# Where the split weights begin: off a 64-byte boundary when they stand still, on it when they are moved

## The chip, the cores and the metric

The kernel is one program on one core of a Trainium2 chip. The metric is the device time of one execution in microseconds (us), taken as the median of the runs shown. TensorE's two clock levels are 1.2 and 2.4 GHz; the profile gives the granted clock as a share of the higher one.

## The reference, cut to what matters

One sequence of 256 tokens with 1024 features passes through two models in turn. The first block is a hybrid mixer (gated linear attention and retention on a projection `u @ w_in`, two branch projections, an output projection) and a mixture of 32 experts. The second block is an HGRN layer, a convolutional feed-forward network, a multi-head latent attention (MLA) layer and a second feed-forward network. What the change touches are the many products of activations and weights in float32:

```python
proj = u @ w_in                                # 1024 x 11280
y_a, y_b = o_gla @ w_br_gla, o_ret @ w_br_ret  # and w_out
u = h @ w_up                                   # the feed-forward network, twice: 1024 x 5632
...
return (jax.nn.silu(gate) * up) @ w_down       # 2816 x 1024
```

The router of the experts multiplies the normed activations with one small matrix of 1024 x 36 (`rw`).

## The kernel before

**Three products for one.** A float32 weight is split in two: `hi` is the weight rounded to the matmul's reduced float32 format, `lo` the rest. The activations are split in the same way (`XH`, `XL` and others). `three` (L599 to L606) adds three matmuls into one PSUM bank: hi with hi, hi with lo, lo with hi. Each matmul has an operand that stands (it is loaded into the array, `LDWEIGHTS`, 128 columns here) and one that is moved past it (64 to 512 columns). In the trace's names the moved operand is first: `bank<-XH,hi` moves `XH` past a standing `hi`, `bank<-hi,t` moves `hi` past standing activations.

**Units and places.** `sp_tile` (L543) brings a weight tile of 1 MB from HBM into one of two or three `raw` buffers. A tile is cut in two units of 128 x 1024 elements, `act_split` (L557, ScalarE) writes the unit's `hi`, `dve_split` (L568, VectorE) its `lo`, TensorE uses both and then frees the place with the semaphore `WU`. Units are numbered in the order of use; the first 121 (`N1`) belong to the first block's mixer and use four places in turn, the other 194 use six (`slot_of`):

```python
def slot_of(u):
    return u % 4 if u < N1 else (u - N1) % 6
```

Tiles that `halves_k` cuts are the ones whose weights are moved (the values, the output projections, all of MLA, the down projections); all others (`halves_c`, `parity`, `whole`) stand.

**Where the places lie.** Each of the first four has 4096 bytes in a row per partition; they follow buffers whose sizes are multiples of 64, from 16640 on, so all four, `hi` and `lo`, begin on a 64-byte boundary. So do the activations. The last two (numbers 4 and 5) lie at the end of memory:

```python
end2 = (top - 16384) // 32 * 32
```

With `top` at 229368 this is 212960, and that is 32 bytes past a 64-byte boundary.

**Which unit gets which place.** The HGRN layer has 40 units. The first feed-forward network begins with unit 40 of the second part, so its standing up units take places 2, 3 and 4, 5 by turns and its moved down units 0, 1. The second one begins with unit 128: its standing units take 0, 1 and 2, 3, its moved ones 4, 5. In all 201 units stand, 24 matmuls each: 89 in the first part, 112 in the second (16, 16, 25, 25, 15 and 15 on places 0 to 5). Of the 114 moved ones 34 have place 4 or 5, 20 of them down units of the second feed-forward network.

**Around it.** The four first pairs of places serve as buffers of expert weights between the two blocks (`where`). The experts' 192 weight loads of 1 MB come on SyncE's queue as their buffers come free. `rw` comes from HBM within the table `prm`, which is loaded at the start (L1251); VectorE multiplies it by a gain into its own place (L1500).

Of the kernel before, what the change touches and what calls it, by code (L numbers as in the profile page):

```python
# [8 lines left out]
F32R = mybir.dt.float32r  # L9
# [3 lines left out]
ALU = mybir.AluOpType  # L13
# [3 lines left out]
P = 128  # L17
# [11 lines left out]
FT = 22  # L29


PCOL = {}
_at = 0
for _name, _n in (("norm_mix_w", 8), ("norm_ffn_w", 8), ("norm_ffn_x", 8), ("norm_mix_2", 16), ("norm_ffn_2", 16), ("norm_fin", 8), ("gk_bias", 4), ("gla_norm", 2),
                  ("ret_norm", 16), ("hgrn_norm", 1), ("q_a", 2), ("kv_a", 2), ("lb", 8), ("conv_w", 264),
                  ("conv_b", 88), ("q_norm", 64), ("k_norm", 64), ("q_nope", 1), ("k_nope", 1), ("rbias", 36), ("rw", 288)):
    PCOL[_name] = _at
    _at += _n
# [154 lines left out]
def layout(nc, io, out, new, banks_ps):  # L193

    low, base, top = 1280, 16640, nc.sbuf_usable_end
    made = [0]

    def at(offset, shape, dt=F32, name="t"):
        made[0] += 1
        return nc.alloc_sbuf_tensor_at(f"{name}_{made[0]}", list(shape), dt, offset=offset)  # L200

    class Room:
# [11 lines left out]
        def new(self, shape, dt=F32, name="t"):  # L214
            return at(self.skip(int(np.prod(shape[1:])) * (1 if dt is U8 else 4)), shape, dt, name)

    fixed = Room(base, top)
# [5 lines left out]
    split_at = fixed.place  # L223
    hi = [fixed.new([P, 1024], F32R, "hi") for _ in range(4)]
    lo = [fixed.new([P, 1024], F32R, "lo") for _ in range(4)]
    prm, cst = fixed.new([P, NPRM], F32, "prm"), fixed.new([P, NCST], F32, "cst")
# [15 lines left out]
    def PR(name, i, n=1):  # L242
        return prm[:, PCOL[name] + i:PCOL[name] + i + n]
# [35 lines left out]
    def add(src, cut):  # L279
        x, y = src.shape[1], src.shape[2]  # L280
        dst = raw[raw_of(len(tiles))][:, 0:x * y].rearrange("p (x y) -> p x y", y=y)
        pieces = cut(dst)
        tiles.append((dst, src, len(units) + len(pieces) - 1))
        for v in pieces:
            units.append((len(tiles) - 1, v))

# [59 lines left out]
    def slot_of(u):  # L346
        return u % 4 if u < N1 else (u - N1) % 6

    def hi_of(u):
        x, y = units[u][1].shape[1], units[u][1].shape[2]  # L350
        return hi[slot_of(u)][:, 0:x * y].rearrange("p (x y) -> p x y", y=y)

    def lo_of(u):
        x, y = units[u][1].shape[1], units[u][1].shape[2]
        return lo[slot_of(u)][:, 0:x * y].rearrange("p (x y) -> p x y", y=y)

# [55 lines left out]
    where += [us_at + 8192 * i for i in (5, 6, 7)] + [gla_at, gla_at + 8192] + [us_at + 8192 * i for i in (0, 1)]  # L412
    where += [raw_at + 8192, raw_at] + [split_at + 8192 * i for i in (1, 3, 0, 2)] + [xh_at]
    W_RAW, W_HI, W_LO = (16, 15), (19, 17), (20, 18)
# [50 lines left out]

    m = Room(region, end2)
    OH2, OL2 = m.new([P, 8, T], F32R, "OH2"), m.new([P, 8, T], F32R, "OL2")
    q_, k_, c_ = m.new([P, 8, T]), m.new([P, 8, T]), m.new([P, 8 * T])
    E_, QE_, KE_ = m.new([P, 8 * T]), m.new([P, 8 * T]), m.new([P, 8 * T])
# [15 lines left out]
    Y = [[m.new([P, 2, T], F32) for _ in range(2)] for _ in range(2)]  # L485
    hd = [m.new([P, 2, T], F32) for _ in range(2)]
    DH, DL = [m.new([P, 2, T], F32R) for _ in range(2)], [m.new([P, 2, T], F32R) for _ in range(2)]
    us, rsb, diag = [m.new([P, 2, T], F32) for _ in range(2)], m.new([P, T], F32), m.new([P, 2, P], F32)
    sq_a, sq_d = m.new([P, 4, 256], F32), m.new([P, 4, 256], F32)

    m = Room(region, tr_end)
    oh_at = m.place
    OH3, OL3 = m.new([P, 8, T], F32R, "OH3"), m.new([P, 8, T], F32R, "OL3")
    xs5 = at(oh_at, [P, 2, D], F32, "xs5")
    cc, cn = at(oh_at + 8192, [P, 2, 512], F32, "cc"), at(oh_at + 12288, [P, 2, 512], F32, "cn")
    kr, krot = m.new([P, 2, 64]), m.new([P, 2, 64])
    CH, CL = m.new([P, 4, T], F32R), m.new([P, 4, T], F32R)
    qn = at(xh_at, [P, 8, T], F32, "qn")
    Kt, Qt, Vt = m.new([P, 2, 8, 192]), m.new([P, 2, 8, 192]), m.new([P, 2, 8, P])
# [9 lines left out]
    WH, WL, WU = new("w_hi_made"), new("w_lo_made"), new("w_unit_used")  # L509
    LD = {n: new(f"{n}_landed") for n in ("x", "prm", "cst", "msk", "gup", "pos", "dec", "wrow", "pos2", "out")}  # L510
    WS = [new(f"expert{i}_landed") for i in range(NS)]
# [10 lines left out]
    def build(pe, dve, act, sp, pool):  # L522
# [22 lines left out]
        def act_split(upto):  # L545
            while at_hi[0] < min(upto, len(units)):
                u = at_hi[0]
                at_hi[0] += 1
                t, v = units[u]
                act.wait_ge(*RAW[raw_of(t)].got(t))  # L550
                if u >= N1 + 6 or 4 <= u < N1:
                    act.wait_ge(*WU.got(u - (4 if u < N1 else 6)))
                elif u >= N1 + 4:
                    act.wait_ge(*MOE.pe.got("dn", NE - 1, 1))
                elif u >= N1:
                    act.wait_ge(*MOE.pe.got(*w_used(slot_end[W_HI[(u - N1) // 2]])))
                act.activation(hi_of(u), v, ACT.Copy).then_inc(*WH.inc(u))  # L557

        def dve_split(upto):
            while at_lo[0] < min(upto, len(units)):  # L560
                u = at_lo[0]
                at_lo[0] += 1
                t, v = units[u]
                dve.wait_ge(*RAW[raw_of(t)].got(t))
                dve.wait_ge(*WH.got(u))
                if N1 <= u < N1 + 4:
                    dve.wait_ge(*MOE.pe.got(*w_used(slot_end[W_LO[(u - N1) // 2]])))
                dve.tensor_tensor(lo_of(u), v, hi_of(u), ALU.subtract).then_inc(*WL.inc(u))  # L568
# [678 lines left out]
        def sp_before():  # L1247
# [189 lines left out]
        def dve_mixer():  # L1437
# [48 lines left out]
            for i in range(8):  # L1486
# [8 lines left out]
                t += 1  # L1495
            rwv = PR("rw", 0, 288).rearrange("p (k n) -> p k n", k=8)
            gain = PR("norm_ffn_w", 0, 8).rearrange("p (k n) -> p k n", n=1).to_broadcast([P, 8, 36])
            dve.wait_ge(*RET.act.got("RH", 3))
            dve.wait_ge(*RET.dve.got("RL", 3))
            dve.tensor_tensor(rw[:, :, :], rwv, gain, ALU.mult).then_inc(*ROUTE.dve.inc("rw"))  # L1500
            dve.memset(g8[:, :, :], -3e38).then_inc(*ROUTE.dve.inc("g8"))
# [1885 lines left out]
```

## Time and profile before

| what | value |
|---|---|
| median of 3 runs | 1529.06 us (1526.15 to 1529.07) |
| span of the profiled execution | 1525.7 us; what lies around the span is not in the trace, the three runs are 0.4 to 3.4 us above it |
| TensorE matmul, busy | 1396.1 us (92%) |
| VectorE, ScalarE busy | 866.2 us (57%), 681.1 us (45%) |
| mean granted clock | 0.969 |
| HBM | 369 MB read, 243 GB/s over the span |

Busy matmul time is no measure of use, since matmuls overlap: one that lasts 283 ns starts 120 ns after the one before it. What counts below is the distance from one start to the next, which the rows of the timeline give when the first and the last of a run of equal matmuls are taken with their count.

### The profile page before, as it was taken

What the parts mean: (1) busy time and instruction counts of PE and PEld (TensorE: products, weight loads), DVE (VectorE), ACT (ScalarE), POOL (GpSimd) and SP (SyncE); (2) the same over time, 40 slices, a digit from 0 to 9 for tenths busy, and PEclk for the clock granted to TensorE, in tenths of its full rate; (3) what the DMA queues carried; (4) which work ended last, traced back from release to release, by engine and by line L of the source; (5) the groups of instructions that cost most, each with busy time, mean ns of one, the idle gap of its engine ahead of it and who ended that gap; (6) DMA issues with size and microseconds to landing.
All of it is one profiled execution on the core that took longest, in us unless ns stands there. A gap on an engine that the chain in (4) does not pass through costs nothing.

```text
span 1525.7 us, 27442 instructions
## 1 busy us (share of the span) xinstructions
PE 1396.1 (92%) x11609; PEld 1196.4 (78%) x11609; DVE 866.2 (57%) x1558; ACT 681.1 (45%) x1185; POOL 13.2 (1%) x14
## 2 busy tenths in 40 slices
PE   7999999999989777778777799999999998999999
PEld 7999999999966434334434399899999987799998
DVE  6786463575522212111121378977987869788776
ACT  6544554644442111111111366566555568565554
POOL 1000000000000000000000010000000000000000
PEclk9999999999989998998888899999999999999999
DMA  7454354568799999999999754335565532546552
GB/s 242 146 168 157 117 176 130 178 230 323 300 399 425 426 425 423 426 426 427 425 427 426 308 165 139 111 111 194 175 208 172 167 108 79 191 149 211 192 169 82
DMA packets 170945, 372.04 MB, mean 244 GB/s; under 512 B 6960, under 2 KB 137136, under 8 KB 146240
## 3 DMA queue, kind: packets, MB, share of 16 engines
q1 hardware_dynamic: 170816, 370.21, 65.2%
q8 instruction: 95, 1.56, 0.4%
q14 instruction: 34, 0.28, 0.1%
HBM read 369.14 MB, written 1.05 MB: 243 GB/s over the span
## 4 chain that ended last, share of the span: by engine, by line
PE 62%; DMA 21%; DVE 9%; ACT 5%; issue 2%; SPq 0%; DVEq 0%; ACTq 0%
PE bank L604 16%; PE bank L606 16%; PE bank L605 16%; DMA wu<-in_expert_w_down_dram 11%; DMA wu<-in_expert_w_up_dram 9%; PE bank L1731 3%; DVE lo L568 3%; PE bank L1703 2%; ACT hi L557 2%; PE bank L835 2%; PE bank L1769 2%; PE bank L1783 1%; DMA raw<-in_w_in_dram 1%; PE bank L944 1%; PE bank L969 1%
## 5 line engine op out<-in xcount | busy, mean ns | idle before, releaser
L568 DVE TENSOR_TENSOR lo<-raw,hi 128x1024 fp32r<-128x1024 f32 (+2 forms) x315 | 376.2, 1216 | 167.4 <-ACT hi L557 166.6
L604 PE MATMUL bank<-XH,hi 128*128 128x256 f32 x1416 | 406.6, 287 | 5.6 <-DVE lo L568 2.8
L606 PE MATMUL bank<-XH,lo 128*128 128x256 f32 x1416 | 400.6, 283 | 0.0
L605 PE MATMUL bank<-XL,hi 128*128 128x256 f32 x1416 | 400.5, 283 | 0.0
L557 ACT ACTIVATE hi<-raw 128x1024 fp32r<-128x1024 f32 (+2 forms) x315 | 321.2, 1049 | 104.0 <-PE bank L606 71.4
L604 PEld LDWEIGHTS bank<-XH,hi 128*128 128x128 f32 x1416 | 271.5, 192 | 8.9 <-issue 5.7
L605 PEld LDWEIGHTS bank<-XL,hi 128*128 128x128 f32 x1416 | 271.5, 192 | 1.1
L606 PEld LDWEIGHTS bank<-XH,lo 128*128 128x128 f32 x1416 | 271.3, 192 | 0.0
L1731 PE MATMUL bank<-wu,xg 128*32 128x256 f32 x2048 | 170.8, 437 | 49.0 <-DMA wu<-in_expert_w_up_dram 44.6
L1731 PEld LDWEIGHTS bank<-wu,xg 128*32 128x32 f32 x2048 | 72.2, 121 | 122.7 <-DMA wu<-in_expert_w_up_dram 61.2
L1769 PE MATMUL bank<-wu,hidT 128*32 128x256 f32 x1024 | 74.2, 410 | 35.4 <-DMA wu<-in_expert_w_down_dram 24.9
L1883 DVE COPY hidT<-bank 128x128 f32<-128x128 f32 x32 | 9.3, 292 | 162.8 <-PE bank L1755 162.7
L1846 ACT ACTIVATE sg<-bank 64x256 f32<-64x256 f32 x32 | 12.0, 376 | 193.0 <-PE bank L1731 193.0
L604 PE MATMUL bank<-hi,XH 128*128 128x256 f32 (+1 forms) x304 | 88.3, 290 | 3.0 <-DVE lo L568 2.9
L1769 PEld LDWEIGHTS bank<-wu,hidT 128*32 128x32 f32 x1024 | 33.5, 116 | 70.9 <-DMA wu<-in_expert_w_down_dram 34.0
L605 PE MATMUL bank<-hi,XL 128*128 128x256 f32 (+1 forms) x304 | 85.8, 282 | 0.0
L606 PE MATMUL bank<-lo,XH 128*128 128x256 f32 (+1 forms) x304 | 85.7, 282 | 0.0
L604 PE MATMUL bank<-hi,t 128*128 128x512 f32 (+1 forms) x208 | 81.6, 392 | 1.4 <-issue 1.0
L605 PE MATMUL bank<-hi,t 128*128 128x512 f32 (+1 forms) x208 | 80.7, 388 | 0.0
L606 PE MATMUL bank<-lo,t 128*128 128x512 f32 (+1 forms) x208 | 80.7, 388 | 0.0
L1703 PEld LDWEIGHTS bank<-hq,uP 128*128 128x128 f32 x512 | 66.5, 210 | 15.2 <-issue 14.8
L1908 DVE TENSOR_TENSOR hid<-sg,bank 64x256 f32<-64x256 f32 x32 | 13.5, 423 | 111.8 <-ACT sg L1846 111.8
(387 smaller groups left out, 2181.2 us busy)
## 6 DMA issues: line engine op xcount, KB each, us to landing
wu<-in_expert_w_gate_dram SPq DMA_DIRECT2D x64, 1024.0 KB, 26.5
wu<-in_expert_w_up_dram SPq DMA_DIRECT2D x64, 1024.0 KB, 26.2
wu<-in_expert_w_down_dram SPq DMA_DIRECT2D x64, 1024.0 KB, 26.5
raw<-in_w_in_dram SPq DMA_DIRECT2D x44, 1024.0 KB, 5.0
raw<-in_ffn_w_up_dram SPq DMA_DIRECT2D x44, 1024.0 KB, 4.9
raw<-in_ffn_w_down_dram SPq DMA_DIRECT2D x22, 1024.0 KB, 4.9
raw<-in_hgrn_w_in_dram SPq DMA_DIRECT2D x16, 1024.0 KB, 5.3
raw<-in_w_branch_ret_dram SPq DMA_DIRECT2D x8, 1024.0 KB, 6.7
```

The lines of the kernel that those rows point to most:

```text
L557: act.activation(hi_of(u), v, ACT.Copy).then_inc(*WH.inc(u))
L568: dve.tensor_tensor(lo_of(u), v, hi_of(u), ALU.subtract).then_inc(*WL.inc(u))
L604: pe.matmul(dst, first[0], first[1], start=start, stop=False)
L605: pe.matmul(dst, second[0], second[1], start=False, stop=False)
L606: return pe.matmul(dst, third[0], third[1], start=False, stop=stop)
L835: done = pe.matmul(b.ap[:, g * P:(g + 1) * P], kl[:, c0:c0 + P], ql[:, c0:c0 + P], start=True, stop=True)
L944: pe.matmul(dst, vals(h, 0, v), S[:, h, 0:2, :].rearrange("p a i -> p (a i)"), start=True, stop=False)
L969: pe.matmul(b_[b][:, 0:T], zsel[:, 7 - h:135 - h], sq[:, j % 4, :], start=(j == 0), stop=(j == n - 1)).then_inc(*X.pe.inc("sum", j))
L1703: done = pe.matmul(b.ap[:, 64 * j:64 * j + 64], uP[:, i, d * P:(d + 1) * P], hq[r % 2][:, i, :, :].rearrange("p n c -> p (n c)"), start=(i ...
L1731: done = pe.matmul(b.ap[32 * j:32 * j + 32, 0:256], xg[r % 2][:, k, c0:c0 + CAP], w_view(n)[:, k % 4, 256 * (j % 2):256 * (j % 2) + 256], ...
L1769: done = pe.matmul(b.ap[32 * j:32 * j + 32, 0:256], hidT[e % 2][:, c % 2, c // 2, :], w_view(n)[:, c % 2, 256 * j:256 * j + 256], start=(c ...
L1783: pe.matmul(b.ap[:, :], sw[:, t_ * P:t_ * P + P], outp[:, 512 * j:512 * j + 512], start=True, stop=True).then_inc(*M.pe.inc("sum", p_, n))
```

## The change

The standing units get a place that begins off the 64-byte boundary, another distance for each of the six places; the moved units get one on it, and each place is 64 bytes longer (`PAD`). The places 4 and 5 move from 32 bytes past a boundary to a boundary plus their distance. Four of the activation pairs that stand while weights move (`OH2`/`OL2`, `DH`/`DL`, `OH3`/`OL3`, `CH`/`CL`) begin 32 bytes past a boundary. `rw` leaves the table `prm` and comes by a load of its own, which SyncE issues later.

```diff
+PAIR, PAD = 8192 + 256, 16
+SHIFT = (4, 12, 2, 1, 6, 14)
...
-                  ("conv_b", 88), ("q_norm", 64), ("k_norm", 64), ("q_nope", 1), ("k_nope", 1), ("rbias", 36), ("rw", 288)):
+                  ("conv_b", 88), ("q_norm", 64), ("k_norm", 64), ("q_nope", 1), ("k_nope", 1), ("rbias", 36)):
...
-    hi = [fixed.new([P, 1024], F32R, "hi") for _ in range(4)]
-    lo = [fixed.new([P, 1024], F32R, "lo") for _ in range(4)]
+    hi, lo = [], []
+    for made_ in (hi, lo):
+        for i in range(2):
+            pair = fixed.skip(PAIR)
+            made_ += [at(pair, [P, 1024 + PAD], F32R, "part"), at(pair + 4160, [P, 1024 + PAD], F32R, "part")]
...
-    end2 = (top - 16384) // 32 * 32
+    end2 = (top - 4 * 4160) // 64 * 64
     for i in range(2):
-        hi.append(at(end2 + 8192 * i, [P, 1024], F32R, "hi"))
-        lo.append(at(end2 + 8192 * i + 4096, [P, 1024], F32R, "lo"))
+        hi.append(at(end2 + 8320 * i, [P, 1024 + PAD], F32R, "hi"))
+        lo.append(at(end2 + 8320 * i + 4160, [P, 1024 + PAD], F32R, "lo"))
...
-            units.append((len(tiles) - 1, v))
+            units.append((len(tiles) - 1, v, 0 if cut is halves_k else 1))
...
+    def part_of(place, u):
+
+        x, y = units[u][1].shape[1], units[u][1].shape[2]
+        o = SHIFT[slot_of(u)] * units[u][2]
+        return place[slot_of(u)][:, o:o + x * y].rearrange("p (x y) -> p x y", y=y)
...
-    where += [raw_at + 8192, raw_at] + [split_at + 8192 * i for i in (1, 3, 0, 2)] + [xh_at]
+    where += [raw_at + 8192, raw_at] + [split_at + PAIR * i for i in (1, 3, 0, 2)] + [xh_at]
...
     m = Room(region, end2)
+    m.skip(32)
     OH2, OL2 = m.new([P, 8, T], F32R, "OH2"), m.new([P, 8, T], F32R, "OL2")
+    m.skip(32)
...
+    m.skip(32)
     DH, DL = [m.new([P, 2, T], F32R) for _ in range(2)], [m.new([P, 2, T], F32R) for _ in range(2)]
+    m.skip(32)
...
+    m.skip(32)
     oh_at = m.place
     OH3, OL3 = m.new([P, 8, T], F32R, "OH3"), m.new([P, 8, T], F32R, "OL3")
+    m.skip(32)
...
+    m.skip(32)
     CH, CL = m.new([P, 4, T], F32R), m.new([P, 4, T], F32R)
+    m.skip(32)
...
             sp.wait_ge(*RET.dve.got("RL", 3))
+            sp.dma_start(rw[:, :, :], io["rw"].rearrange("p (k n) -> p k n", k=8)).then_inc(*LD["rw"].inc(by=16))
             for n in range(1, 8):
...
-            rwv = PR("rw", 0, 288).rearrange("p (k n) -> p k n", k=8)
...
-            dve.tensor_tensor(rw[:, :, :], rwv, gain, ALU.mult).then_inc(*ROUTE.dve.inc("rw"))
+            dve.wait_ge(*LD["rw"].got())
+            dve.tensor_tensor(rw[:, :, :], rw[:, :, :], gain, ALU.mult).then_inc(*ROUTE.dve.inc("rw"))
```

`SHIFT` counts elements of four bytes: 16, 48, 8, 4, 24 and 56 bytes.

## Rows read from the trace of the kernel before

**Rows 1.** The page: busy time; the costliest matmul group: count, busy, mean ns, idle before.
```profile
PE 1396.1 (92%) x11609; PEld 1196.4 (78%) x11609; DVE 866.2 (57%) x1558; ACT 681.1 (45%) x1185; POOL 13.2 (1%) x14
...
L604 PE MATMUL bank<-XH,hi 128*128 128x256 f32 x1416 | 406.6, 287 | 5.6 <-DVE lo L568 2.8
```
**Rows 2.** The page, chain that ended last, by engine.
```profile
PE 62%; DMA 21%; DVE 9%; ACT 5%; issue 2%; SPq 0%; DVEq 0%; ACTq 0%
```
**Rows 3.** Windows by stage: stretch, length, busy us by engine, granted clock, DMA.
```profile
20.00:397.00 377.00, 373.87 (x3019) 369.62 (x3018) 232.24 (x336) 186.76 (x268) 0.00 (x0) 1.00 0.54 179
...
440.00:867.00 427.00, 336.60 (x3648) 184.47 (x3647) 77.42 (x185) 69.17 (x227) 0.00 (x0) 0.90 1.01 422
867.00:1047.00 180.00, 169.97 (x1370) 164.42 (x1371) 146.07 (x263) 113.89 (x180) 6.18 (x3) 0.99 0.41 134
1047.00:1230.00 183.00, 182.43 (x1314) 172.30 (x1313) 150.45 (x232) 104.35 (x140) 1.80 (x1) 1.00 0.53 174
1230.00:1331.00 101.00, 93.10 (x564) 81.23 (x563) 79.79 (x248) 70.30 (x163) 0.00 (x0) 1.00 0.42 135
1331.00:1525.70 194.70, 190.49 (x1338) 177.76 (x1336) 152.69 (x222) 105.25 (x146) 0.00 (x0) 1.00 0.48 160
```
**Rows 4.** Chain in order of time, first feed-forward network, 1057 to 1092 us.
```profile
by line: PE bank L604 33.5%; PE bank L605 33.4%; PE bank L606 33.1%
```
**Rows 5.** Timeline, TensorE, second feed-forward network, places 0 to 3: start, length.
```profile
1382.56 0.28 PE L606 MATMUL bank<-XH,lo 128*128 128x256 f32 x1
...
1391.20 0.28 PE L606 MATMUL bank<-XH,lo 128*128 128x256 f32 x1
```
**Rows 6.** Timeline, TensorE, first feed-forward network, places 4 and 5.
```profile
1064.76 0.28 PE L606 MATMUL bank<-XH,lo 128*128 128x256 f32 x1
...
1068.96 0.28 PE L606 MATMUL bank<-XH,lo 128*128 128x256 f32 x1
```
**Rows 7.** Timeline, TensorE, MLA, 64 columns moved, places 0 and 1.
```profile
1251.60 0.28 PE L604 MATMUL bank<-hi,XH 128*128 128x64 f32 x1
...
1254.17 0.28 PE L606 MATMUL bank<-lo,XH 128*128 128x64 f32 x1
```
**Rows 8.** Timeline, TensorE, first network's down units, moved, places 0 and 1.
```profile
1071.18 0.39 PE L604 MATMUL bank<-hi,t 128*128 128x512 f32 x1
...
1075.26 0.39 PE L604 MATMUL bank<-hi,t 128*128 128x512 f32 x1
```
**Rows 9.** Timeline, TensorE, second network's down units, moved, places 4 and 5.
```profile
1409.12 0.39 PE L604 MATMUL bank<-hi,t 128*128 128x512 f32 x1
...
1413.32 0.40 PE L604 MATMUL bank<-hi,t 128*128 128x512 f32 x1
```
**Rows 10.** Timeline, TensorE, MLA, 256 columns moved, places 4 and 5.
```profile
1243.02 0.28 PE L604 MATMUL bank<-hi,XH 128*128 128x256 f32 x1
...
1245.50 0.28 PE L604 MATMUL bank<-hi,XH 128*128 128x256 f32 x1
```
**Rows 11.** Lines by shape, VectorE: 1057 to 1228 us, then 1338 to 1511 us.
```profile
L568 DVE TENSOR_TENSOR lo<-raw,hi 128x1024 fp32r<-128x1024 f32 x59 | 71.0, 1222 | 11.2 <-ACT hi L557 11.2
...
L568 DVE TENSOR_TENSOR lo<-raw,hi 128x1024 fp32r<-128x1024 f32 x61 | 73.7, 1223 | 14.8 <-ACT hi L557 14.8
```
**Rows 12.** DMA, 0 to 30 us: GB/s in 40 slices; issues, KB each, us to landing.
```profile
GB/s 0 0 82 158 415 415 423 392 349 349 430 374 107 168 388 388 388 447 410 453 418 351 386 388 356 94 201 355 386 400 40 0 0 0 0 0 0 100 296 378
...
prm<-in_prm_dram SPq DMA_DIRECT2D x1, 452.5 KB, 7.3
```
**Rows 13.** Chain in order of time, the start: start, us, what.
```profile
11.56 7.90 DMA raw<-in_w_in_dram
```
**Rows 14.** Window as in rows 3; SyncE's timeline; L1500: ns, first and last start.
```profile
340.00:360.00 20.00, 20.00 (x169) 20.00 (x168) 9.27 (x11) 8.12 (x10) 0.00 (x0) 1.00 1.02 373
...
335.73 0.37 SPq L543 DMA_DIRECT2D raw<-in_w_branch_ret_dram  x1
...
L1500 DVE TENSOR_TENSOR rw<-prm x1: 451/451/451, 397.8 to 397.8; 128x288 f32<-128x288 f32 x1
```

More of the change, by code:

```diff
@@ L347, in slot_of @@
         return u % 4 if u < N1 else (u - N1) % 6
+    def part_of(place, u):
+        x, y = units[u][1].shape[1], units[u][1].shape[2]
+        o = SHIFT[slot_of(u)] * units[u][2]
+        return place[slot_of(u)][:, o:o + x * y].rearrange("p (x y) -> p x y", y=y)
     def hi_of(u):
-        x, y = units[u][1].shape[1], units[u][1].shape[2]
-        return hi[slot_of(u)][:, 0:x * y].rearrange("p (x y) -> p x y", y=y)
+        return part_of(hi, u)
     def lo_of(u):
-        x, y = units[u][1].shape[1], units[u][1].shape[2]
-        return lo[slot_of(u)][:, 0:x * y].rearrange("p (x y) -> p x y", y=y)
+        return part_of(lo, u)
     m = Room(region, top)
@@ L509, in layout @@
     WH, WL, WU = new("w_hi_made"), new("w_lo_made"), new("w_unit_used")
-    LD = {n: new(f"{n}_landed") for n in ("x", "prm", "cst", "msk", "gup", "pos", "dec", "wrow", "pos2", "out")}
+    LD = {n: new(f"{n}_landed") for n in ("x", "prm", "cst", "msk", "gup", "pos", "dec", "rw", "wrow", "pos2", "out")}
     WS = [new(f"expert{i}_landed") for i in range(NS)]
@@ L548, in act_split @@
                 at_hi[0] += 1
-                t, v = units[u]
+                t, v, _ = units[u]
                 act.wait_ge(*RAW[raw_of(t)].got(t))
@@ L562, in dve_split @@
                 at_lo[0] += 1
-                t, v = units[u]
+                t, v, _ = units[u]
                 dve.wait_ge(*RAW[raw_of(t)].got(t))
@@ L3368 @@
              "q_nope": columns(g["mla_q_norm_2"][:, 0:P]), "k_nope": columns(g["mla_k_norm_2"][:, 0:P]),
-             "rbias": row(rbias), "rw": rw}
+             "rbias": row(rbias)}
     arrays = {n: np.ascontiguousarray(g[n]) for n in INS}
     arrays["prm"] = np.ascontiguousarray(np.concatenate([parts[n] for n in PCOL], 1))
+    arrays["rw"] = np.ascontiguousarray(rw)
     arrays["prm2"] = np.ascontiguousarray(row(g["norm_final_w"]))
```

## The prediction

> **What bounds the kernel now.** I read the page first: TensorE is busy 92% of the span [rows 1], and the chain that ended last is TensorE for 62% and DMA for 21% [rows 2]. The windows by stage show where each holds [rows 3]. From 440 to 867 us the DMA queues are full (1.01 busy, 422 GB/s): the experts' weights set that stage, and a faster matmul in it is worth nothing. From 20 to 397 us TensorE is busy 373.9 of 377.0 us, in the two feed-forward networks 182.4 of 183.0 and 190.5 of 194.7; in HGRN and MLA it idles some 10 and 8 us. In the first network the chain consists of L604 to L606 alone [rows 4]. So the split matmuls set the time outside the experts, and what one of them takes is read from the distance between starts, not from the 287 ns that it lasts [rows 1].
>
> The timeline then shows that the place does matter now. In the second feed-forward network the weights stand on places 0 to 3, on a boundary: 72 starts cover 8.64 us, 120.0 ns each [rows 5]. In the first one, where they stand on places 4 and 5, 32 bytes past a boundary, 36 starts cover 4.20 us: 116.7 ns [rows 6]. Same shape, same moved `XH`, full clock in both. When the weights are moved the sign turns: 512 columns from a boundary, 18 starts in 4.08 us, 226.7 ns [rows 8]; from 32 bytes past it, 18 in 4.20 us, 233.3 ns [rows 9]. At 256 moved columns the displaced one is at 21 starts in 2.48 us, 118.1 ns, under the 120.0 again [rows 10]. With 64 moved columns, where the moved side can hardly be the limit, 23 starts take 2.57 us, 111.7 ns [rows 7]: the nearest row to what loading 128 columns takes when nothing is in its way.
>
> **The change part by part.** Only 0 and 32 bytes are in the trace; none of the six new distances is. I bound a standing matmul of 256 columns by 111.7 ns from below [rows 7] and from above by what the worst displaced read in the trace adds, 6.6 ns [rows 8, 9], to 120.0: 126.6 ns. Between them I go by the nearest place: 16, 48 and 24 bytes are at least 16 from a boundary and count as the displaced row, 116.7, a gain of 3.3 ns on a place that was on the boundary; 8, 4 and 56 bytes are within 8 bytes of one and count as half way, 118.35, a gain of 1.65.
>
> - First part, 89 standing units of 24 matmuls (the group of 1416 matmuls of L604 is 177 of all 201 units [rows 1], the branch projections the other 24). Places 0 and 1 (16, 48 bytes): 45 units, 1080 matmuls, 3.56 us. Places 2 and 3 (8, 4): 44 units, 1056 matmuls, 1.74 us. All of it lies on the path, since TensorE has 3 us of idle time in 377 [rows 3], and the experts' stage behind it begins when these matmuls free its buffers: 5.3 us.
> - Feed-forward networks: 22 units on places 0 and 1, 528 matmuls, 1.74 us; 42 on 2 and 3, 1008 matmuls, 1.66 us; 12 on place 4 go from 32 to 24 bytes, nothing; 12 on place 5 go from 116.7 to 118.35, 288 matmuls, a loss of 0.48 us. Sum 2.9 us, all on the path [rows 4].
> - HGRN: 10, 8, 3 and 3 units in the same order: 0.79 + 0.32 - 0.12 = 1.0 us, of which I take half, as TensorE waits there for others [rows 3]: 0.5 us.
> - Moved weights back on the boundary: 20 down units of the second network, 12 matmuls each, 240 times 6.6 ns [rows 8, 9]: 1.6 us. Of the other 14, eight with 256 columns lose 1.9 ns [rows 5, 10], 192 matmuls, 0.4 us, four with 512 gain 0.3 us, two with 384 are left out: nothing.
> - Activations that now stand 32 bytes past a boundary while weights are moved from one: not in the trace at 512 columns. Bounds: a gain of 8.3 ns (120.0 less 111.7) and a loss of 6.6; I take the 3.3 of the standing weights [rows 5, 6]. `DH`, `DL`: 44 units of 12, 528 matmuls, 1.7 us. `OH2`, and MLA's `CH` and `OH3`: 384 matmuls, 1.3 us, half of it on the path, 0.6 us.
> - The start: `prm` is 144 KB shorter of 452.5 [rows 12]. It is ahead of the weight tile whose landing holds the chain at 11.56 us for 7.90 us [rows 13], in a queue that moves about 400 GB/s there [rows 12]: 0.4 us.
> - `rw`'s own load goes out at about 335 us, ahead of a 1 MB tile [rows 14], in a stretch where DMA is 1.02 busy and TensorE still 20.0 of 20.0. That tile comes 0.4 us later; the raw buffers and units made ahead hide it. VectorE's new wait is 60 us behind the issue (397.8 against 335.7) and waits for nothing; were it late, the last splits of that part would queue behind it. Cost 0; without the cover 0.4 us.
> - VectorE and ScalarE write and read the displaced places. The split takes 1222 ns in the network with places 4 and 5 among the standing ones and 1223 ns in the other [rows 11]: 0. At 4 or 8 bytes this is not shown; VectorE has 32 us of slack in 183 [rows 3], about half a microsecond on each of the 59 splits.
>
> Sum: 5.3 + 2.9 + 0.5 + 1.6 + 1.7 + 0.6 + 0.4 = 13.0 us. The profiled execution's span of 1525.7 us becomes 1512.7; the median of the runs shown, 1529.06 us, becomes 1516.
>
> The Trainium skill has a rule against this change: "TensorE: Matmul & The Clock Gate", section "Step-by-step: what each phase is for", says that TensorE reads the moved and the standing operand through two independent ports, so that loading the next weights takes nothing from the running matmul. By that rule every place is alike, rows 5 and 6 would show one distance, and the change is worth the 0.4 us of the start, 1528.7 us. The trace disagrees at 32 bytes, 120.0 against 116.7 ns.
>
> **The rivals.**
> - *Every place off the boundary frees the load.* If the 120.0 ns comes from both streams beginning alike, any displacement could end it, down to 111.7 ns. For it: on the boundary the distance is the same 120.0 through all 72 starts. Against it: 32 bytes, as far off as one can be, gave 3.3 ns of 8.3. First part 2136 times 8.3 ns, 17.7 us; networks 1536 times 8.3 and 576 times 5.0, 15.6 us; HGRN half of 4.3; `DH` 4.4; the other activations 1.6; the moved ones and the start 2.0: 43 us, 1486 us. VectorE would still fit (150 us busy in what is then some 170 [rows 3]).
> - *The gain shrinks evenly with the distance.* 16 and 48 bytes are worth half, 24 three quarters, 8 and 56 a quarter, 4 an eighth of 3.3 ns: first part 2.5 us, networks 0.6 with places 4 and 5 at a loss, HGRN 0.1, the rest unchanged 4.3 (1.6 + 1.7 + 0.6 + 0.4), in all 7 us: 1522 us. Two rows of distances can't tell this from my sum.
> - *The other side: places that are no multiple of 16 bytes cost more than the boundary.* 8, 4, 24 and 56 bytes, places 2 to 5. For it: at 512 columns a displaced read costs 6.6 ns [rows 8, 9]. Against it: that read is the moved one, and 32 is a multiple of 16. At 6.6 ns over 120.0: 1056 and 1008 matmuls, 13.6 us, 576 on places 4 and 5 that lose 9.9, 5.7 us, half of HGRN's 2.7, together 20.7 us, less 5.7 us from places 0 and 1 and the 4.3 us: slower by 10.7 us, 1540 us. With a price of 2.8 ns per matmul it comes out even (2808 matmuls and 2.1 us lost on places 4 and 5 against 10.0 us); from 3.9 ns on it is slower by 0.2%. The Trainium skill, "SBUF — State Buffer", section "Door 1: The DMA port swizzle", names lines of 16 bytes and a penalty for each new line; by it these four places read 33 lines for 128 columns where the others read 32. No row here has such a place.
> - *The place of a standing weight does nothing* and the rows differ for another reason, such as the stage: 1528.7 us. Against it: places 4 and 5 have their 116.7 ns right behind the 120.0 of places 2 and 3 in the same network.
>
> **How the numbers follow.** 0.2% is 3 us, about what a measurement of this kernel can tell from no change. My sum, with what lies around it (1509 to 1519 us): 0.42. The even shrinking: 0.24. Freed wholly or for the most part: 0.10. Places off 16 bytes cost more: 0.17, of which 0.12 beyond 1532 us and 0.05 about even. Nothing: 0.07. Faster 0.42 + 0.24 + 0.10 = 0.76; same 0.05 + 0.07 = 0.12; slower 0.12. The range reaches down about half way to the freed case, 1500 us, and up to no change, 1529 us, which leaves out about 0.05 below and 0.13 above.
>
> **What would show it.** In the timeline of the changed kernel each place has stretches of its own: starts at 116 to 117 ns in the retention branch (now 120.0 throughout) and for places 0 and 1 in the second network; 118 to 119 ns for places 2, 3 and 5; down units at 226.7 ns or less in both networks. The networks should take 183.0 and 194.7 us less some 2 and 4 us, the first part 377 less 5; the experts' stage should keep its length and begin earlier. Wrong would make it: starts over 120 ns on places 2 to 5; down units at 233 ns with `DH` off the boundary; splits longer than 1222 ns; a gap of TensorE behind L1500.

## The result, and the profile after

The changed kernel takes 1525.37 us (median of 11 runs, 1522.67 to 1527.27) against 1529.06 us (11 runs, 1526.15 to 1531.45): a ratio of 0.9974, 95% interval 0.9965 to 0.9984. That is 3.7 us faster, where 13 were forecast. The profiled execution has a span of 1522.9 us.

The windows by stage of the changed kernel, same columns as [rows 3]:

```profile
20.00:397.00 377.00, 371.49 (x3019) 366.69 (x3018) 233.10 (x338) 187.79 (x269) 0.00 (x0) 1.00 0.54 180
...
867.00:1047.00 180.00, 170.55 (x1390) 165.62 (x1390) 147.20 (x268) 112.72 (x181) 7.99 (x4) 0.99 0.41 131
1047.00:1230.00 183.00, 182.58 (x1296) 170.64 (x1295) 149.94 (x226) 104.88 (x139) 0.00 (x0) 1.00 0.53 174
...
1331.00:1522.90 191.90, 187.72 (x1326) 174.98 (x1326) 150.74 (x219) 103.88 (x144) 0.00 (x0) 1.00 0.48 160
```

The first line is a first warning: the same 3019 matmuls start in 377 us, with 2.4 us less busy time. The first feed-forward network did not become shorter: from its first to its last split matmul it takes 189.4 us, before 188.2. The second one, to the end of the program, takes 192.9 us, before 194.1. From the first matmul of HGRN to the end it is 652.2 us against 652.6; what was gained lies ahead of HGRN.

**What each place shows.** In the retention branch units of 24 matmuls follow each other without a pause, so the distance between the first matmuls of two units, divided by 24, is what one takes. The timeline of TensorE (start, length; places 1, 2, 3, 0 and 1 in turn):

```profile
360.10 0.28 PE L620 MATMUL bank<-RH,part 128*128 128x256 f32 x1
...
362.97 0.28 PE L620 MATMUL bank<-RH,part 128*128 128x256 f32 x1
...
365.76 0.28 PE L620 MATMUL bank<-RH,part 128*128 128x256 f32 x1
...
368.60 0.28 PE L620 MATMUL bank<-RH,part 128*128 128x256 f32 x1
...
371.44 0.28 PE L620 MATMUL bank<-RH,part 128*128 128x256 f32 x1
```

Place 1 (48 bytes) 2.87 us, 119.6 ns; place 2 (8 bytes) 2.79, 116.3; place 3 (4 bytes) 2.84, 118.3; place 0 (16 bytes) 2.84, 118.3. Before it was 120.0 for all four, as in [rows 5]. In the first network place 4 (24 bytes) shows 117.9 ns and place 5 (56 bytes) 119.8, where both had 116.7 [rows 6].

**The moved down units.** The rows that answer to [rows 8], 18 starts in the first network, moved from the boundary past `DH` 32 bytes off it:

```profile
1101.69 0.40 PE L620 MATMUL bank<-part,t 128*128 128x512 f32 x1
...
1105.89 0.40 PE L620 MATMUL bank<-part,t 128*128 128x512 f32 x1
```

and those that answer to [rows 9], the second network:

```profile
1389.38 0.40 PE L620 MATMUL bank<-hi,t 128*128 128x512 f32 x1
...
1393.59 0.39 PE L620 MATMUL bank<-hi,t 128*128 128x512 f32 x1
```

4.20 us are 233.3 ns, before 226.7; 4.21 us are 233.9, before 233.3. The one got worse by all that a displaced read costs, the other got nothing.

**Where a faster matmul waits.** The chain of the changed kernel around 50 us (start, us, what):

```profile
39.78 5.76 DMA raw<-in_w_in_dram
...
50.27 0.95 ACT part L573
...
51.25 1.24 DVE part L584
...
52.62 0.55 PE bank L620
```

and TensorE's timeline there:

```profile
49.72 0.28 PE L622 MATMUL bank<-part,XH 128*128 128x256 f32 x1
52.62 0.55 PE L620 MATMUL bank<-part,XH 128*128 128x256 f32 x1 [2.62 <-DVE part L584]
52.97 0.41 PE L621 MATMUL bank<-part,XL 128*128 128x256 f32 x1
...
55.32 0.41 PE L620 MATMUL bank<-part,XH 128*128 128x256 f32 x1
```

A weight tile's landing and its splits set when TensorE goes on: 52.62 us, before 52.53. It came to that point 0.4 us earlier (49.72, before 50.16) and stood still for it. Then the matmuls from 52.97 to 55.32 us start 213 ns apart: the granted clock between 50 and 55 us is 0.72 on average, before 1.00, so for some 13 matmuls it is the lower of the two levels. Before, the pause was 2.37 us between starts and the clock stayed; here it was 2.90 us and it fell. The slow matmuls cost 1.1 us (12 times 95 ns), more than the 0.4 us that had been won.

That the longer pause made the clock fall is not shown. At the same point of the program the pause was 2.85 us in experiment 7, and the clock stayed; in experiment 11, whose matmuls up to there are those of the kernel before, it was 2.25 us, and 17 matmuls at 213 ns followed a little later. The windows of the two, first experiment 7, then 11 (granted clock 1.00 and 0.76):

```profile
50.00:55.00 5.00, 2.48 (x21) 2.51 (x22) 3.85 (x8) 3.17 (x4) 0.00 (x0) 1.00 0.23 57
...
55.00:60.00 5.00, 5.00 (x36) 5.00 (x36) 3.98 (x5) 0.98 (x2) 0.00 (x0) 0.76 0.54 171
```

So the 1.1 us is what this execution lost there; that the change causes it is not shown.

### The profile page after: what moved, and what is told of

Read it like the earlier page. It is cut to its first block, busy times and chain, and to the rows that moved or that the text cites. A ratio compares the mean times of both kernels' runs of the same rounds, so it can differ in the third digit from the quotient of the medians.

```text
span 1522.9 us, 27444 instructions
## 1 busy us (share of the span) xinstructions
PE 1390.4 (91%) x11609; PEld 1186.9 (78%) x11609; DVE 866.0 (57%) x1558; ACT 681.6 (45%) x1185; POOL 13.2 (1%) x14
## 4 chain that ended last, share of the span: by engine, by line
PE 59%; DMA 23%; DVE 10%; ACT 5%; issue 2%; SPq 1%; DVEq 0%; ACTq 0%
DMA wu<-in_expert_w_down_dram 18%; PE bank L620 16%; PE bank L622 16%; PE bank L621 16%; DMA wu<-in_expert_w_up_dram 4%; PE bank L1748 2%; DVE part L584 2%; PE bank L1720 2%; PE bank L1786 2%; PE bank L851 1%; ACT part L573 1%; DMA raw<-in_w_in_dram 1%; DVE lo L584 1%; DVE t L923 1%; PE bank L960 1%
## 5 line engine op out<-in xcount | busy, mean ns | idle before, releaser
L584 DVE TENSOR_TENSOR part<-raw,part 128x1024 fp32r<-128x1024 f32 x251 | 300.4, 1217 | 154.8 <-ACT part L573 153.9
L620 PE MATMUL bank<-XH,part 128*128 128x256 f32 x1176 | 335.6, 285 | 5.8 <-DVE part L584 2.0
L621 PE MATMUL bank<-XL,part 128*128 128x256 f32 x1176 | 330.2, 281 | 0.0
L622 PE MATMUL bank<-XH,part 128*128 128x256 f32 x1176 | 330.2, 281 | 0.0
L573 ACT ACTIVATE part<-raw 128x1024 fp32r<-128x1024 f32 x251 | 256.6, 1052 | 94.6 <-PE bank L622 56.1
L620 PEld LDWEIGHTS bank<-XH,part 128*128 128x128 f32 x1176 | 221.6, 188 | 9.1 <-issue 5.0
L621 PEld LDWEIGHTS bank<-XL,part 128*128 128x128 f32 x1176 | 221.5, 188 | 1.1
L622 PEld LDWEIGHTS bank<-XH,part 128*128 128x128 f32 x1176 | 221.5, 188 | 0.0
L584 DVE TENSOR_TENSOR lo<-raw,hi 128x1024 fp32r<-128x1024 f32 (+1 forms) x64 | 76.3, 1213 | 13.5 <-ACT hi L573 13.3
L620 PE MATMUL bank<-part,XH 128*128 128x256 f32 (+1 forms) x256 | 74.8, 292 | 3.2 <-DVE part L584 3.2
L622 PE MATMUL bank<-part,XH 128*128 128x256 f32 (+1 forms) x256 | 72.4, 283 | 0.0
L621 PE MATMUL bank<-part,XL 128*128 128x256 f32 (+1 forms) x256 | 72.4, 283 | 0.0
L573 ACT ACTIVATE hi<-raw 128x1024 fp32r<-128x1024 f32 (+1 forms) x64 | 64.9, 1043 | 11.0 <-PE bank L622 11.0
```

Source lines behind the costliest of these rows:

```text
L620: pe.matmul(dst, first[0], first[1], start=start, stop=False)
L621: pe.matmul(dst, second[0], second[1], start=False, stop=False)
L622: return pe.matmul(dst, third[0], third[1], start=False, stop=stop)
```

## The experiments

"By starts" means below: for each kind of unit and place the mean distance between starts in the trace, against that of the kernel before, times the number of matmuls, summed. "Bytes" are counted from a multiple of 256 bytes, for a reason that the second experiment gives; the changed kernel's standing units have 16, 112, 8 and 68 bytes on places 0 to 3, and on places 4 and 5 `hi` at 216 and 120 and `lo` at 24 and 184. In the kernel before places 0 to 3 are at 0 and places 4 and 5 at 224. `DH` is at 0 before and at 32 in the changed kernel.

Experiments 1 to 4 and 9 start from the changed kernel, 5 to 8, 10 and 11 from the kernel before, 12 from the ninth. Numbers 6, 7, 8 and 10 also have `rw`'s own load.

| kernel | median us | before beside it | ratio, 95% interval | by starts, us |
|---|---|---|---|---|
| the change | 1525.37 | 1529.06 | 0.9974 (0.9965 to 0.9984) | -4.9 |
| 1 activations on a boundary | 1523.96 | 1528.77 | 0.9972 (0.9963 to 0.9982) | -6.3 |
| 2 distances zero | 1527.44 | 1528.77 | 0.9992 (0.9983 to 1.0002) | -4.1 |
| 3 all 8 bytes | 1522.69 | 1528.77 | 0.9967 (0.9954 to 0.9980) | -11.1 |
| 5 `XH` displaced | 1529.61 | 1529.04 | 1.0004 (0.9991 to 1.0016) | +0.3 |
| 8 all moved ones displaced | 1530.30 | 1529.04 | 1.0012 (0.9998 to 1.0025) | -0.3 |
| 9 all 8 bytes, places 256 apart | 1514.88 | 1529.42 | 0.9905 (0.9892 to 0.9919) | -18.8 |
| 10 all 192 bytes | 1520.12 | 1529.42 | 0.9949 (0.9930 to 0.9967) | -11.4 |
| 11 `DH` alone | 1530.87 | 1529.42 | 1.0004 (0.9993 to 1.0015) | +1.7 |
| 12 second part alone | 1521.58 | 1529.22 | 0.9945 (0.9925 to 0.9965) | -9.8 |

Numbers 4, 6 and 7 were run once, for their traces: 1524.79, 1524.27 and 1522.92 us.

**1. The activations back on a boundary.**

```diff
-    m.skip(32)
     DH, DL = [m.new([P, 2, T], F32R) for _ in range(2)], [m.new([P, 2, T], F32R) for _ in range(2)]
-    m.skip(32)
```

(the same for `OH2`, `OH3` and `CH`)

> The changed kernel with the four activation pairs (OH2, DH, OH3, CH and their partners) back on a 64-byte boundary; the six places as changed. Theory A (a moved weight of 512 columns is fastest when it and the standing activations begin alike; the 32 bytes given to DH are the loss): down units go from 233.5 and 233.9 ns to 226.7 in both networks, 528 x 7 ns = 3.7 us less, MLA 0.2 us less, 1521.5 us. Rival (the places themselves, now 4160 bytes apart, hold the moved units at 233): down units stay at 233 to 234 ns and the time at 1525.4 us.

First network, 18 starts across places 0 and 1:

```profile
1103.71 0.39 PE L612 MATMUL bank<-part,t 128*128 128x512 f32 x1
...
1106.43 0.40 PE L612 MATMUL bank<-part,t 128*128 128x512 f32 x1
...
1107.82 0.39 PE L612 MATMUL bank<-part,t 128*128 128x512 f32 x1
```

The first twelve, place 0, take 2.72 us, 226.7 ns; the next six, place 1, 1.39 us, 231.7. In the second network places 4 and 5 stay at 234.0 and 232.2 ns. By starts the down units gain 1.4 us. The medians differ by 1.4 too, but each kernel beside its own runs of the kernel before gives 0.9972 and 0.9974, so the times don't show this gain. Both theories are half right: `DH` costs place 0 its 6.6 ns, and places 1, 4 and 5 do not have 226.7 although they begin on a 64-byte boundary.

**2. All distances zero.**

```diff
-SHIFT = (4, 12, 2, 1, 6, 14)
+SHIFT = (0, 0, 0, 0, 0, 0)
```

> The changed kernel with all six distances zero, so every place begins on a 64-byte boundary also when it stands, but 4160 bytes (65 times 64) after its neighbour and not 4096. Theory A (only the distance from a 64-byte boundary counts): standing units at 120.0 ns on all six places, down units at 233.5, 1531 us. Rival (where the place lies beyond 64 bytes counts too, as the moved units of the first part suggest, which went from 120.0 to 118.0-119.1 ns though they stayed on a boundary): standing units at 118 to 119 ns on the places that moved by an odd multiple of 64, and a time of 1526 us or less.

The retention branch shows 2.88 us a unit on places 0 and 2 (119.9 ns) and 2.83 on places 1 and 3 (117.9). All four begin on a 64-byte boundary; 1 and 3 begin 64 bytes past a multiple of 128. So 64 bytes is not the unit in which to count. The time hardly differs from that of the kernel before, 0.9992.

**3. All places 8 bytes past a boundary**, activations on it.

```diff
+SHIFT = (2, 2, 2, 2, 2, 2)
```

> All six places stand 8 bytes past a boundary, the distance of place 2, which shows 116.3 ns; the activation pairs on a boundary. Theory A (the distance decides, whatever the place): 116.3 ns on every place; against the changed kernel 4.0 us less in the first part, 5.2 us less in the second and 3.7 us less in the down units, 1512.5 us. Rival (place 2 is fast for where it lies, not for its 8 bytes): places 0, 1, 3, 4, 5 stay at 118 to 120 ns, only the down units gain, 1521.5 us.

Places 2, 3 and 0 in the retention branch, by the starts of their first matmuls:

```profile
349.95 0.28 PE L612 MATMUL bank<-RH,part 128*128 128x256 f32 x1
...
352.72 0.28 PE L612 MATMUL bank<-RH,part 128*128 128x256 f32 x1
...
355.56 0.28 PE L612 MATMUL bank<-RH,part 128*128 128x256 f32 x1
...
358.34 0.28 PE L612 MATMUL bank<-RH,part 128*128 128x256 f32 x1
```

2.77 us (115.4 ns) on place 2, 2.84 (118.3) on place 3, 2.78 (115.8) on place 0: neither theory. The places whose base is a multiple of 128 gain 4.5 ns, the others 1.7. Places 4 and 5, whose bases differ by 128 within 256 bytes, show 116.2 and 118.4.

**4. The six distances permuted.**

```diff
-SHIFT = (4, 12, 2, 1, 6, 14)
+SHIFT = (2, 1, 4, 12, 14, 6)
```

> The same six distances on other places: 8, 4, 16, 48, 56 and 24 bytes on places 0 to 5. Theory A (the distance decides): places 0 to 5 at 116.3, 118.4, 118.4, 119.6, 119.8 and 117.9 ns, each distance taking its duration with it; 0.7 us over the changed kernel. Rival (where the place lies decides): places 0 to 5 keep 118.4, 119.6, 116.3, 118.4, 117.9, 119.8 ns.

Retention branch, places 0 to 3: 116.4, 118.4, 118.2 and 119.5 ns; in the networks places 4 and 5 119.3 and 118.2. Each distance took its duration with it, the rival falls. The permutation kept each distance on a place of the same kind (0 or 64 bytes), so it says nothing against the second experiment.

**5. The moved operand displaced instead.** If only the distance between the two operands counted, `XH` 8 bytes early would do what weights 8 bytes late do.

```diff
-    XH, XL = fixed.new([P, 8, T], F32R, "XH"), fixed.new([P, 8, T], F32R, "XL")
+    fixed.skip(256)
+    XH, XL = [off(fixed.skip(8192) - 8, [P, 8, T], "X") for _ in range(2)]
...
-    end2 = (top - 16384) // 32 * 32
+    end2 = (top - 16384) // 256 * 256
```

> The kernel before, with XH and XL beginning 8 bytes ahead of a multiple of 256 bytes and all six places on such a multiple (4 and 5 too); OH, RH and DH stay on one. No weight stands off a boundary. Theory A (the distance between the two operands decides, whichever of them is displaced): standing units that move XH at about 116 ns on every place, those that move OH or RH in the branch projections still at 120.0, down units at 226.7 in both networks; 6.9 us less in the first part and 11.3 in the second, of which waits may keep some in the first: 1511 to 1516 us. Rival (the standing weight's own address decides): standing units at 120.0 ns on all six places, also 4 and 5, only the second network's down units gain: 1529 us.

Places 4 and 5 in the first network, which had 116.7 ns [rows 6]:

```profile
1086.77 0.28 PE L610 MATMUL bank<-X,hi 128*128 128x256 f32 x1
...
1089.65 0.28 PE L610 MATMUL bank<-X,hi 128*128 128x256 f32 x1
...
1092.53 0.40 PE L610 MATMUL bank<-hi,t 128*128 128x512 f32 x1
```

2.88 us each, 120.0 ns. The theory of the distance falls, the rival's 120.0 ns and 1529 us are what came. In the same run, where `XH` stands and weights are moved past it (`gv`, `rv`), the distance went from 119.7 to 117.7 ns: displaced by 8 bytes as the standing operand it helps, as the moved one it does nothing.

**6 and 7. Twelve places.** The places lie at fixed bytes, standing and moved alike.

```diff
+    OFF = (12, 24, 32, 48, 96, 128)
+    for made_ in (hi, lo):
+        four = fixed.skip(16384 + 256)
+        made_ += [off(four + 4096 * i + OFF[i]) for i in range(4)]
```

> The kernel before (with rw's own load) with places 0 to 5 beginning 12, 24, 32, 48, 96 and 128 bytes past a multiple of 256, standing and moved alike; activations on such a multiple. Theory with a period of 256 bytes: 128 bytes is a distance of its own, 118.4 ns as place 5 with its lo at 128 suggested; 32 bytes need not equal the 116.8 of 32 bytes short. Rival (period of 128): 128 bytes behaves as zero, 120.0 ns. Of the down units, places 0 and 1 (12, 24 bytes) and 4 and 5 (96, 128): 226.7 ns only where the distance counts as zero, so at 233 for all four by a period of 256, at 226.7 on place 5 by one of 128. No timing gain expected from it: 1520 to 1528 us.

> As the sweep before it, with 160, 192, 224, 240, 4 and 252 bytes on places 0 to 5. Period of 256: 224 bytes gives the 116.8 ns that the kernel before shows on places 4 and 5, 192 something between 117 and 119, 240 and 252 near 116 if the curve is alike on both sides of zero, near 119 if it is not. Rival (period of 128): 160 as 32 bytes, 192 as 64 (117.9), 240 as 112 (119.6), 4 as 68 (118.4). Down units at 230 to 235 ns.

Standing units of 256 columns, ns per matmul in the retention branch, from all runs (for 4, 96, 128 and 252 bytes from the networks):

| bytes past a multiple of 256 | ns |
|---|---|
| 0 | 120.0 |
| 4 | 118.0 |
| 8 | 115.5 (3rd, 9th), 116.4 (the change) |
| 12 | 117.1 |
| 16 | 118.2 |
| 24 | 120.1, the mean of units at 118.7 and at 121.7 |
| 32, 48 | 118.2, 117.7 |
| 64, 68, 72 | 117.9, 118.4, 118.3 |
| 96, 112, 128 | 117.4, 119.5, 119.2 |
| 160 | 119.7 |
| 192 | 116.7 in the 7th, the mean of units at 117.8 and at 113.3; 117.8 where all have it (10th) |
| 224 | 117.5 (7th), 116.7 (places 4 and 5 of the kernel before) |
| 240 | 117.3 |
| 252 | 120.0 |

There is no slope from a boundary to its middle that one could interpolate: 8 bytes give most, 24 on average nothing, and the curve is not alike on both sides of a multiple: 4 bytes past it give 2 ns, 4 bytes short of it nothing. A period of 128 bytes for standing units is near at 128 (119.2 against 120.0) and missed at 240 (117.3, where 112 has 119.5). The down units are at 229 to 236 ns on all of these places except at 252 bytes (227.8); at 128 bytes they have 232.8 and not zero's 226.7.

The place alone doesn't settle a unit's time. On place 1 of the seventh kernel (192 bytes), by the starts of first matmuls in the retention branch:

```profile
357.30 0.28 PE L611 MATMUL bank<-RH,part 128*128 128x256 f32 x1
...
360.12 0.28 PE L611 MATMUL bank<-RH,part 128*128 128x256 f32 x1
...
368.62 0.28 PE L611 MATMUL bank<-RH,part 128*128 128x256 f32 x1
...
371.34 0.28 PE L611 MATMUL bank<-RH,part 128*128 128x256 f32 x1
```

2.82 us (117.5 ns) for one unit and 2.72 (113.3) for the next one on the same place, between the same neighbouring places. What decides between the two no run shows, so a nanosecond between two rows of the table should not be relied on.

**8. The fifth kernel with `OH` and `RH` displaced too**, and `rw`'s own load.

```diff
+    OH, OL = [off(m.skip(8192) - 8, [P, 8, T], "O") for _ in range(2)]
...
+    RH, RL = off(rv_at - 8, [P, 16, T], "RH"), off(gla_at - 8, [P, 16, T], "RL")
```

> The fifth kernel, and OH, OL, RH and RL 8 bytes ahead too, with rw's own load: by theory A about 116 ns for all 201 standing units. 24 more units of 24 matmuls at 4.4 ns are 2.5 us, the start 0.4: 1508 to 1513 us if the first part's gain reaches the experts' weight loads. Rival (the first part is kept by its waits on weight tiles and splits, and the experts' stage by its loads): within 1 us of the fifth.

120.0 ns in the branch projections as before, 1530.3 us: the fifth experiment again, on other tiles. The output projection's units, past which `OH` stands, went from 120.0 to 117.6 ns.

**9. Places a multiple of 256 apart, standing at 8 bytes, moved at 0.**

```diff
+    SHIFT = 2
+    eight = [place_at(split_at + 4352 * i) for i in range(8)]
+    hi, lo = eight[:4], eight[4:]
...
+        o = max(SHIFT, 0) * units[u][2] - min(SHIFT, 0) * (1 - units[u][2])
```

> All six places lie on a multiple of 256 bytes when their weights are moved and 8 bytes past it when they stand (4352 bytes from one to the next); activations on such a multiple, rw's own load. Theory B (what counts is where the standing operand itself begins within 256 bytes, and for the moved one that it begins on a multiple): 115.6 to 116.4 ns on all six places, moved units as before (120.0 and 226.7 ns, now also in the second network); by starts 9 us less in the first part and 11 in the second, of which waits for weight tiles keep about half of the first: 1514 us. Rival (two places of the run with 8 bytes were fast and two slow for another reason than their 64 bytes, such as which units share a pair): places 1, 3 and 5 stay at 118.3 ns, 1520 us.

Places 3, 4 and 5 in the first network, and the down units of the second (places 4, 5):

```profile
1076.99 0.28 PE L619 MATMUL bank<-XH,part 128*128 128x256 f32 x1
...
1079.76 0.28 PE L619 MATMUL bank<-XH,part 128*128 128x256 f32 x1
...
1082.54 0.28 PE L619 MATMUL bank<-XH,part 128*128 128x256 f32 x1
...
1085.31 0.40 PE L619 MATMUL bank<-part,t 128*128 128x512 f32 x1
...
1385.50 0.40 PE L619 MATMUL bank<-part,t 128*128 128x512 f32 x1
...
1389.59 0.39 PE L619 MATMUL bank<-part,t 128*128 128x512 f32 x1
```

2.77, 2.78 and 2.77 us, 115.5 ns on all; 18 down units' starts in 4.09 us, 227.2 ns, where [rows 9] had 233.3. 1514.9 us, 14.5 us less than before and 10 less than the change: the best version of the study. What theory B forecast for these places came, in number and place. Of 18.8 us by starts 14.5 arrive; the chain of this run from 340 to 425 us, by line, shows one place where the rest is kept:

```profile
by line: DMA raw<-in_w_branch_ret_dram 33.7%; DVE part L583 12.7%; ACT part L572 10.8%; PE bank L619 8.4%; PE bank L621 8.0%; PE bank L620 8.0%; DMA raw<-in_w_out_dram 7.2%; PE bank L1562 4.0%; issue 3.1%; DVE sig_a L1508 2.6%; ACT OH L1442
```

The same view of the kernel before:

```profile
by line: PE bank L604 31.1%; PE bank L606 30.9%; PE bank L605 30.8%; PE bank L1546 4.0%; PE bank L1533 2.1%; DVE t L1629 0.5%; DVE t L1635 0.3%; DVE t L1632 0.2%; issue 0.2%; DVEq L79 0.0%
```

There the matmuls themselves were the chain; with faster ones it is the loads of two weight tiles, which share the queues with the experts' weights (0.89 DMA from 340 to 380 us before, 0.90 now). Two windows of the ninth kernel:

```profile
340.00:380.00 40.00, 39.49 (x340) 39.15 (x339) 22.24 (x29) 16.37 (x20) 0.00 (x0) 1.00 0.90 327
380.00:400.00 20.00, 17.36 (x143) 16.67 (x142) 12.99 (x20) 8.42 (x11) 0.00 (x0) 1.00 0.53 176
```

TensorE is busy 17.4 of 20 us behind those loads, before 19.97. The output projection's last matmul came at 419.0 us, before at 420.2: of 8.7 us by starts in the first part little is left at its end in this execution. That is no fixed share: in the tenth kernel, whose first part gains 8.5 us by starts, the output projection's last matmul came at 413.9 us in its one trace, 6.4 us earlier than before, and HGRN began 6.5 us earlier.

**10. All places at 192 bytes**, standing and moved.

```diff
+    fixed.skip(192)
     split_at = fixed.place
...
+    end2 = (top - 16384 - 192) // 256 * 256 + 192
```

> The kernel before (with rw's own load) with all six places 192 bytes past a multiple of 256, standing and moved alike. In the sweep place 1 stood there and showed 113.9 ns in the second network and 115.7 to 117.8 elsewhere. Theory B: 114 to 117 ns on all six places, moved units of 256 columns near 117, down units at 233 ns in both networks (1.5 us lost in the first); 1513 to 1518 us. Rival (the 113.9 belonged to what the neighbouring units left, not to the address): 117 to 118 ns, 1520 us.

117.8 ns on nearly all standing units of all six places, 233.3 in the down units: the rival's number. But five units of the first part took 113.3 or 113.4 ns here too, as these two on places 1 and 2:

```profile
112.70 0.28 PE L605 MATMUL bank<-XH,hi 128*128 128x256 f32 x1
...
115.42 0.28 PE L605 MATMUL bank<-XH,hi 128*128 128x256 f32 x1
```

That is 2.72 us, 113.3 ns, with every place at 192 bytes, so neighbours at other distances are not what gives it. What does stays open. New is that the moved units of 256 columns fell from 119.7 to 115.0 ns (`gv`, `rv`), with the output projection's 3.5 of the 11.4 us by starts. Standing at 8 bytes, moved units of 256 columns at 192 and those of 512 at 0, all in one kernel, wasn't tried.

**11. `DH` alone displaced** in the kernel before.

```diff
+    m.skip(32)
     DH, DL = [m.new([P, 2, T], F32R) for _ in range(2)], [m.new([P, 2, T], F32R) for _ in range(2)]
```

> The kernel before with DH and DL alone displaced by 32 bytes. In the first network weights on a boundary are then moved past displaced activations, in the second both begin 32 bytes past one. Theory B (each operand counts for itself, and 512 columns want both on a multiple): 233 ns in both networks, 1.5 us lost in the first, nothing in the second: 1530 us. Rival (the two have only to begin alike): 233 ns in the first, 226.7 in the second, 1.7 us gained there, 1529 us. My own term of the prediction (a displaced standing operand gains 3.3 ns): 223 and 230 ns, 1527 us.

18 starts in the first network, and 18 in the second:

```profile
1109.37 0.40 PE L605 MATMUL bank<-hi,t 128*128 128x512 f32 x1
...
1113.57 0.40 PE L605 MATMUL bank<-hi,t 128*128 128x512 f32 x1
...
1397.54 0.40 PE L605 MATMUL bank<-hi,t 128*128 128x512 f32 x1
...
1401.74 0.39 PE L605 MATMUL bank<-hi,t 128*128 128x512 f32 x1
```

4.20 us in both, 233.3 ns. Weights on a boundary past a displaced `DH` cost what displaced weights past `DH` on a boundary cost, and both displaced cost the same again. This is theory B's forecast; the two rivals' 226.7 and 223 ns are not there. The second network tests the first rival only as counted from 64 bytes: from 256, `DH` stands at 32 and the weights at 224, so they don't begin alike, and no run has 512 columns with both displaced by the same distance from 256. By starts it is 1.7 us, too little for the interval of the times.

**12. The 8 bytes only behind the experts.**

```diff
-        o = max(SHIFT, 0) * units[u][2] - min(SHIFT, 0) * (1 - units[u][2])
+        o = SHIFT * units[u][2] * (u >= N1)
```

> The ninth kernel with its 8 bytes only for the units behind the experts (from unit 121 on); the first part's standing weights are back on a multiple of 256 bytes, 120.0 ns. By starts the first part then loses 89 x 24 x 4.2 ns = 9.0 us. Theory C (waits for weight tiles, for splits and the clock's falls behind them swallow about half of what the first part gains): 1517 to 1520 us. Rival, the prediction's step (all of it lies on the path): 1523 to 1524 us. Rival (none of it does, since the experts' loads set what follows): 1515 us.

1521.6 us. Against the ninth kernel the ratios differ by 0.0040, 6 us, where theory C had 2 to 5 and the step of the prediction 8 to 9; with the intervals of both it lies anywhere from 1 to 11. Only that nothing of the first part's gain arrives is excluded. The chain from 340 to 425 us is TensorE's again, as before. How much the waits keep on average stays open.

## Why the prediction was wrong

The direction was right, but the gain was forecast at 13.0 us and is 3.7. That the time lies in the range is no merit of the sum: the range reached up to no change, 1529 us, and terms of both signs cancelled. The distances between starts of the changed kernel account for 4.9 us, so most of the miss is in the terms, not in what hid them.

- **What bounds the kernel, and that the place matters:** right. That nothing comes of a place (1528.7 us) is excluded by the 2.79 us of place 2.
- **The step that failed first: moved units on the boundary (1.6 us) and `DH` off it (1.7 us).** Forecast 3.3 us gained, by starts 1.9 us lost (1.6 in the first network, 0.3 in the second). This is 5.2 us of the miss. I took the standing weights' gain at 256 columns for standing activations at 512, against a bound in my own rows, the 6.6 ns of loss [rows 8, 9]; experiment 11 measured that loss for `DH` alone. It cancelled the other term as well: bringing moved weights back is worth something only while the operand that stands beside them is on a multiple too (experiment 9: 227 ns; experiment 1: 234.0 and 232.2 on places 4 and 5, whose bases are only multiples of 64).
- **The step that failed next: "between them I go by the nearest place".** First part 5.3 us forecast, 3.6 by starts; networks 2.9 forecast, 1.7. Places 0 and 1 were to gain 3.3 ns and gained about 1.3 and 0.3; places 2 and 3 were to gain 1.65 and gained 3.5 and 1.5. Together 2.9 us of the miss. Distance from a 64-byte boundary was the wrong scale: by bytes past a multiple of 256, place 1 stood at 112 and place 3 at 68, and the table above has no slope.
- **Place 5 loses, place 4 keeps:** 3.0 and 1.1 ns lost, for 1.65 and nothing.
- **What I did not list:** the moved units of the first part stayed on a 64-byte boundary and still went from 119.8 to 118.6 ns on average, 1.0 us. Experiment 2, whose places have no distances but the same new strides, has this too (118.9 ns past `XH`), and experiment 9, with strides of a multiple of 256, does not (119.7). It was in the diff: 4160 is 65 times 64. Places 1 and 3, which moved by 64 bytes, show 118.2 and 118.1 ns, places 0 and 2, which are still on a multiple of 256, 119.1 and 118.9; why those two changed at all is open.
- **HGRN, 0.5 us:** by starts 0.7, but the stage takes 173.3 us from its first to its last split matmul, before 173.7; its own waits keep it. **`OH2`, `OH3`, `CH`, 0.6 us:** MLA lost 0.2 by starts.
- **The start, 0.4 us:** nothing. The chain comes to the first weight tile at 11.62 us, before 11.56 [rows 13], and its first matmul at 12.4 in both. **`rw`'s load:** cost nothing; its product runs at 396.6 us without a wait. **The splits:** 1223 ns a piece on VectorE in the first network, before 1222 [rows 11], nothing at 4 or 8 bytes, right.
- **"All of it lies on the path":** not quite. Of 4.9 us by starts 3.7 arrive, of 11.1 in experiment 3 6.1, of 18.8 in experiment 9 14.5. The 3 us of idle time in the first 377 us [rows 3] are no bound for what faster matmuls will wait: the pause at 50 us grew from 2.37 to 2.90 us, and in experiment 9 the loads at 369 and 383 us took some back.

Of the rivals, the even shrinking (1522 us) and no effect at all (1528.7) lie equally near the measured time, and both are wrong: the first has the wrong curve, as its 8 bytes were worth a quarter, and they are worth most; the second is excluded by place 2. Places off 16 bytes do not cost more than the boundary's 120.0 ns: place 2 is the fastest of the six, 116.3 ns, and 115.5 in experiment 9. By the rule of the Trainium skill ("SBUF — State Buffer", section "Door 1: The DMA port swizzle"), an estimate, it reads one line of 16 bytes more. The Trainium skill's rule of two independent ports ("TensorE: Matmul & The Clock Gate", section "Step-by-step: what each phase is for") would by the prediction's reading make every place alike, and that is contradicted by every run here whose places differ within 256 bytes, as 115.5 against 120.0 ns. At 512 columns `DH` alone displaced cost 6.6 ns (experiment 11), although a load of 128 columns had fitted into 111.7 ns [rows 7]: that speaks for two reads that hinder each other, which the rule excludes, but no run here shows how. Why the place counts stays open.

## What to carry to other kernels

Two addresses in a trace don't make a curve: before a place is changed for speed, run a sweep of bytes over one steady stretch and read the distance between starts there, of several units on each place. Count the offset of each operand for itself, standing and moved, at the column count at hand, and look at strides too, since a pad of 64 bytes moved all the neighbours. Add up the starts by kind of unit first; if the sum is far from the time, look for the load that the faster stretch now waits for.

## What the runs showed of the hardware

- A matmul of 256 columns with a new 128-column weight each time took 115.5 ns (8 bytes) to 120.0 ns (0 bytes) from start to start by where the standing operand begins within 256 bytes, at the full clock; a moved operand 8 bytes before a multiple left 120.0. Units on one place could still differ, 113.3 and 117.8 ns at 192 bytes, 118.7 and 121.7 at 24.
- At 512 columns both operands on a multiple of 256 gave 226.7 ns, either one displaced by 32 bytes 233, both displaced (by 32 bytes past a multiple and 32 short of one) 233.
- A pause of 2.90 us between starts was followed by some 13 matmuls at 213 ns, the lower clock level, one of 2.25 us by 17; pauses of 2.37 and 2.85 us at the same point were followed by none. In these traces the length of the pause does not tell whether the clock falls.
